# Gate rows and decay rows within the attention gate stage, clears waited for later, two tiles loaded early

## The chip, the cores and the metric

The kernel runs on one core of a Trainium2 chip. The metric is the device time of one launch in microseconds (us). Five engines run their own instruction streams and meet at semaphores: TensorE (PE, matmuls into PSUM), VectorE (DVE), ScalarE (ACT), GpSimd (POOL) and SyncE (SP). DMAs are issued from SP, ACT and POOL.

## The reference

One inference step of a hybrid backbone: 1024 latent tokens and 128 prompt tokens, width 1024, two layers. Every layer does this (cut to what matters here):

```
m = silu(cond) @ w_mod[l] + b_mod[l]           # shift, scale, gate
h = rms_norm(x, g_pre) * (1 + scale) + shift
x = x + gate * rms_norm(mixer_l(h), g_post)
```

The mixer of layer 0 is attention beside a gated linear recurrence (GLA) in chunks of 64 tokens; that of layer 1 is windowed attention beside a gated delta rule, run for four heads one after the other. Each branch's output is multiplied by the SiLU of its own gate projection, both go through one output projection. The delta rule needs, for each token and head, a decay `-exp(a_log) * softplus(a + dt_bias)`, its cumulative sums over a block and their exponentials. All data is 32-bit floating point.

## The kernel before, in words

The instruction streams are written out by hand, engine by engine, as stages: modulation, then for each layer the query/key/value projection (`qkv`), attention (`att`), the attention branch's gate (`gateA`), the recurrence (`gla` in layer 0, twelve delta stages in layer 1), its gate (`gateB`), and the output projection with the residual (`fin`). Nothing plans the order; it is the order in the code. Most stages end in `phase_end`: PE, ACT and DVE drain, count up a semaphore and wait until all three have. `stores_done` lets an engine also wait until SP has seen a stage's stores land.

**`gateA`.** For each of four blocks of 128 features the gate projection goes over the 1152 tokens in groups of 512, 512 and 128: 12 groups, n = 0 to 11. PE runs 8 accumulating matmuls for a group (`gateA_pe`, line 1038) into one of two PSUM banks, ACT applies SiLU (`gateA_act`, line 1056), DVE multiplies the attention output by it (`gateA_dve`, line 1068), and after each block SP stores 128 x 1152 values of it to `yA_gated` (`gateA_sp`, line 1081). Behind the 12 groups comes the residual's gate vector: `gates_pe` computes two rows (one for each of the two conditions) by 64 small matmuls (`rows_pe`, line 280) with weights that ACT loaded at the stage's start; `gates_dve` copies them to SBUF and adds the bias (lines 360 and 362); PE broadcasts them over 128 partitions (line 352); DVE multiplies by the post-norm weight into `gg` (line 365), which `fin` reads much later.

In layer 1 the stage also prepares the decays of the delta rule (`ab_...`). PE sums them over the blocks ahead of group 6 (`ab_sums_pe`, into PSUM banks 4 to 6); behind all 12 groups ACT takes their logarithm, copies and exponentials (`ab_sums_act`, lines 1803 to 1807), PE transposes them (line 1784), ACT copies the transposed rows (line 1809), and SP stores these to `decay_rows`, from where the delta stages read them back for each head. The attention gate's weights sit in one of two weight slots; PE's count `w_used` behind group 11 lets POOL load the next chunk into that slot (line 2320).

**`gla`.** DVE first clears the states and some buffers and counts `gla_zero`; SP then loads the initial states into them (`gla_in` counts 9 transfers). PE, ACT and DVE wait for these. PE's first work is a projection of queries and keys (`q_and_k`, line 1422), then a rank projection (line 1429) with weights of the chunk `bvr`.

**`fin` to `qkv`.** `fin_sp` stores the 9 tiles of the layer's result; behind the last store's landing and `phase_seen`, `qkv_sp` loads layer 1's input tiles 0 to 2 (`ada_load`, line 384) into three buffers `a_x`, then the cached keys (line 498) and values. `qkv_dve` waits for the cached keys (`qkv_in`) before it scales the first tile (line 411); ACT computes the tile's statistics before that (lines 393 to 397); PE then transposes the tile (line 427).

Of the kernel before, what the change touches and what calls it, by code (L numbers as in the profile page):

```python
# [23 lines left out]
D = 1024  # L24
# [4 lines left out]
NT = NS + 1  # L29
# [3 lines left out]
QW = 512  # L33
# [69 lines left out]
def backbone(nc, x_prompt, x_sample, c, cache_attn_k, cache_attn_v, state_gla, cache_swa_k, cache_swa_v,  # L103
# [5 lines left out]
    with ctx:  # L109
# [120 lines left out]
        MOD_AT = {"mod0": 7 * D, "gateA0": 0, "gateB0": NT * QW, "fin0": 3 * QW + 2 * D, "gateA1": 20 * D}  # L230
# [115 lines left out]

        def gates_pe(pe, l):
            rows_pe(pe, mod_weights(pe, f"gateA{l}"), 2).then_inc(sm("grow_ps"), 1)
            pe.wait_ge(sm("gate_rows"), l + 1)
            for cnd in range(2):  # L350
                for j in range(2):
                    mm = pe.matmul(ps[:, 4 + 2 * cnd + j, :], cst("sel", cnd, P)[0:2, :],
                                   grow[0:2, j * 512:(j + 1) * 512], start=True, stop=True)
            mm.then_inc(sm("gate_ps"), 1)

        def gates_dve(v, l):
# [5 lines left out]
            v.tensor_tensor(grow[0:2, :], grow[0:2, :], gb2[0:2, :], ALU.add).then_inc(sm("gate_rows"), 1)  # L362
            v.wait_ge(sm("gate_ps"), l + 1)
# [5 lines left out]
        NX = 3  # L369
# [92 lines left out]
        a_x = [ar_.take(D) for _ in range(NX)]  # L462
        a_xh = [ar_.take(D)]
        ar_ = Region(qr.at)
# [26 lines left out]
        def qkv_sp(sp, l, n):  # L491
            if l:
                phase_seen(sp, n)
            for t in range(NX):
                ada_load(sp, l, t)
# [530 lines left out]
        def gateA_pe(pe, l):  # L1026

            w = weights(pe, f"ga{l}")
            for n in range(12):
# [3 lines left out]
                if l == 1 and n == 6:  # L1033
                    ab_sums_pe(pe)
                if n >= 2:
                    pe.wait_ge(sm("gA_silu"), 12 * l + n - 1)
# [4 lines left out]
            if l == 1:  # L1041

                ab_rows_pe(pe)
            gates_pe(pe, l)
            phase_end(pe)

        def gateA_act(act, l):
# [9 lines left out]
            if l == 1:  # L1057
                ab_sums_act(act)
            phase_end(act)

        def gateA_dve(v, l):
# [7 lines left out]
            if l == 1:  # L1069
                ab_sums_dve(v)  # L1070
            gates_dve(v, l)
# [144 lines left out]
        def fin_sp(sp, l, n):  # L1216
            phase_seen(sp, n)
            for t in range(NT + 2):
# [8 lines left out]
                if t >= 2:  # L1227
                    u = t - 2
                    sp.wait_ge(sm("res_done"), NT * l + u + 1)
                    sp.dma_start(x_rows(1, u), f_o[u % 2]).then_inc(sm(f"y_stored{u % 2}"), 16)  # L1230
            for u in (NT - 1, NT - 2):
# [181 lines left out]
        def gla_pe(pe):  # L1413
            wqk = weights(pe, "bqk")
            pe.wait_ge(sm("gla_zero"), 1)
# [85 lines left out]
            wv = weights(pe, "bvr")  # L1501
            pe.wait_ge(sm("gla_in"), GLA_IN)
            rank_and_qk(0)
# [278 lines left out]
        def ab_rows_pe(pe):  # L1782
            pe.wait_ge(sm("ab_act"), 2)
            pe.transpose(ps[0:N72, 7, 0:P], c_gc, ident).then_inc(sm("ab_pe"), 1)
            pe.wait_ge(sm("ab_act"), 3)
# [14 lines left out]
        def ab_sums_act(act):  # L1800
# [6 lines left out]
            act.activation(c_dec, ps[:, 6, 0:N72], ACT.Exp).then_inc(sm("ab_act"), 1)  # L1807
            act.wait_ge(sm("ab_pe"), 3)
# [646 lines left out]
```

## Time and profile before

| what | value |
|---|---|
| device time, median of 3 (lowest, highest) | 2135.91 us (2133.51, 2136.01) |
| the profiled execution: its time, its span | 2138.68 us, 2136.9 us |
| mean granted TensorE clock | 0.937 of full |
| busy: PE, DVE, ACT, POOL | 88%, 44%, 35%, 15% |
| the chain that ended last: PE, issue, DVE, ACT, DMA | 67%, 7%, 7%, 4%, 4% |
| HBM traffic | 54 GB/s over the span |

One execution was profiled. Times in rows count from the start of its span. A row of the chain of waits is a piece of the work that ended last, with its start, its length and what it was: an engine's instructions by line, a transfer, an engine's sequencer (PEq, DVEq, SPq), or "issue", in which the engine waited for nothing that the profile shows. The granted clock is a share of 2.4 GHz; 0.50 is the lower level, 1.2 GHz.

### The profile page before, as it was taken

What the parts mean: (1) busy time and instruction counts of PE and PEld (TensorE: products, weight loads), DVE (VectorE), ACT (ScalarE), POOL (GpSimd) and SP (SyncE); (2) the same over time, 40 slices, a digit from 0 to 9 for tenths busy, and PEclk for the clock granted to TensorE, in tenths of its full rate; (3) what the DMA queues carried; (4) which work ended last, traced back from release to release, by engine and by line L of the source; (5) the groups of instructions that cost most, each with busy time, mean ns of one, the idle gap of its engine ahead of it and who ended that gap; (6) DMA issues with size and microseconds to landing.
All of it is one profiled execution on the core that took longest, in us unless ns stands there. A gap on an engine that the chain in (4) does not pass through costs nothing.

```text
span 2136.9 us, 29732 instructions
## 1 busy us (share of the span) xinstructions
PE 1890.4 (88%) x11988; PEld 1205.1 (56%) x11988; DVE 934.9 (44%) x1848; ACT 743.2 (35%) x1617; POOL 323.6 (15%) x323
## 2 busy tenths in 40 slices
PE   3996999897999989888996989898989988899898
PEld 1654444343555554576565654447758668486476
DVE  2676555002233364523455531156355463553533
ACT  2551444410222222421442452134344343442521
POOL 0000676800000000000000442003003030030000
PEclk8996999998999999999897999999989999999999
DMA  8001000032000025253102002111110110203132
GB/s 318 30 14 68 1 1 1 0 111 71 0 1 0 1 82 206 92 184 111 63 9 72 1 1 101 64 25 32 29 30 3 28 41 11 58 3 103 45 119 89
DMA packets 61578, 118.42 MB, mean 55 GB/s; under 512 B 5192, under 2 KB 28012, under 8 KB 61313
## 3 DMA queue, kind: packets, MB, share of 16 engines
q1 hardware_dynamic: 40321, 57.60, 8.4%
q0 software_dynamic: 8640, 33.75, 4.5%
q10 hardware_dynamic: 12480, 25.17, 3.3%
q8 instruction: 95, 1.56, 0.3%
q14 instruction: 42, 0.34, 0.1%
HBM read 96.47 MB, written 19.96 MB: 54 GB/s over the span
## 4 chain that ended last, share of the span: by engine, by line
PE 67%; issue 7%; DVE 7%; ACT 4%; DMA 4%; PEld 3%; POOL 3%; DVEq 2%; POOLq 1%; ACTq 1%; PEldq 0%; SPq 0%
PE ps L532 9%; PE ps L1038 6%; PE ps L1095 6%; PEld ps L1861 3%; PE ps L1422 3%; PE ps L1447 3%; PE ps L904 3%; PE ps L1262 3%; PE ps L1263 3%; PE ps L1264 3%; PE ps L866 2%; PE ps L889 2%; PE ps L1861 2%; DVE work L935 2%; POOL work L840 2%
## 5 line engine op out<-in xcount | busy, mean ns | idle before, releaser
L840 POOL TENSOR_TENSOR work<-gg,work 128x512 f32<-128x512 f32 (+3 forms) x208 | 227.2, 1112 | 213.0 <-ACT gg L1003 171.9
L935 DVE TENSOR_REDUCE work<-ps 128x1 f32<-128x512 f32 (+2 forms) x272 | 145.1, 563 | 124.1 <-PE ps L866 122.6
L1861 PE MATMUL ps<-hT,wring 128*128 128x512 f32 (+1 forms) x576 | 190.6, 493 | 8.0 <-SPq L2231 5.5
L532 PE MATMUL ps<-wring,hT 128*128 128x512 f32 (+2 forms) x576 | 194.0, 495 | 0.0
L1003 ACT ACTIVATE gg<-ps 128x512 f32<-128x512 f32 (+3 forms) x256 | 128.6, 517 | 147.5 <-PE ps L890 86.6
L1861 PEld LDWEIGHTS ps<-hT,wring 128*128 128x128 f32 x576 | 95.9, 193 | 104.0 <-issue 100.0
L532 PEld LDWEIGHTS ps<-wring,hT 128*128 128x128 f32 x576 | 109.5, 193 | 79.1 <-issue 71.0
L1038 PE MATMUL ps<-hT,wring 128*128 128x512 f32 (+1 forms) x384 | 130.4, 502 | 4.3 <-DVEq L184 4.3
L1095 PE MATMUL ps<-wring,hT 128*128 128x512 f32 x288 | 127.5, 606 | 4.3 <-SPq L1641 2.5
L866 PE MATMUL ps<-kA,qA 128*128 128x128 f32 (+3 forms) x336 | 115.5, 382 | 17.0 <-DVE window_r L923 5.8
L1262 PE MATMUL ps<-hT_r,f_yh 128*128 128x512 f32 x288 | 117.7, 409 | 7.7 <-DVE wring_r L1321 7.7
L889 PE MATMUL ps<-qA,kA 128*128 128x512 f32 (+3 forms) x256 | 109.6, 428 | 13.2 <-ACT gg L1003 9.9
L904 PE MATMUL ps<-gg,work 128*64 128x512 f32 (+3 forms) x512 | 120.4, 550 | 0.9 <-ACT gg L1003 0.9
L2320 POOL DMA_DIRECT2D wring<-in_w_in_odd x17 | 16.2, 959 | 681.3 <-PEq L1863 240.5
L1264 PE MATMUL ps<-hT_r,f_yl 128*128 128x512 f32 x288 | 115.5, 401 | 0.0
L866 PEld LDWEIGHTS ps<-kA,qA 128*128 128x128 f32 x336 | 71.8, 219 | 61.1 <-DVE work L935 42.7
L1038 PEld LDWEIGHTS ps<-hT,wring 128*128 128x128 f32 x384 | 65.1, 196 | 70.9 <-issue 63.9
L1095 PEld LDWEIGHTS ps<-wring,hT 128*128 128x128 f32 x288 | 55.7, 194 | 75.4 <-issue 75.4
L889 PEld LDWEIGHTS ps<-qA,kA 128*128 128x128 f32 x256 | 49.9, 195 | 84.3 <-ACT gg L1003 42.5
L890 PE MATMUL ps<-qB,kB 65*128 65x512 f32 (+3 forms) x256 | 95.2, 372 | 0.0
L1330 DVE SCALAR_TENSOR_TENSOR work<-ps,work,gg 128x1024 f32<-128x1024 f32 x18 | 23.1, 1284 | 145.7 <-ACT work L1305 145.7
L2320 POOL DMA_DIRECT2D wring<-in_w_in_even x6 | 5.3, 885 | 475.6 <-PEq L1450 254.7
(303 smaller groups left out, 3343.6 us busy)
## 6 DMA issues: line engine op xcount, KB each, us to landing
work<-in_w_mod ACTq DMA_DIRECT2D x10, 2048.0 KB, 13.1
work<-in_x_sample SPq DMA_DIRECT2D x16, 512.0 KB, 6.7
wring<-in_w_in_even POOLq DMA_DIRECT2D x4, 2048.0 KB, 9.4
out_y_sample<-work SPq DMA_DIRECT2D x16, 512.0 KB, 3.0
work<-out_y_sample SPq DMA_DIRECT2D x16, 512.0 KB, 4.9
wring<-in_w_in_odd POOLq DMA_DIRECT2D x3, 2048.0 KB, 8.7
wring<-in_w_in_odd POOLq DMA_DIRECT2D x12, 512.0 KB, 6.3
yA_gated<-work SPq DMA_DIRECT2D x8, 576.0 KB, 2.8
```

The lines of the kernel that those rows point to most:

```text
L532: mm = pe.matmul(ps[:, 2 * (t % 2) + b, 0:n], hT[:, k, t * P:(t + 1) * P], w[:, k, :], start=(k == 0), stop=(k == KD - 1))
L840: mm = pool.tensor_tensor(to, pT[2 * (i % 2) + j][:, 0:(qb - qa) * P], to, ALU.add)
L866: mm = pe.matmul(ps[:, unit_bank(l, h, m), i * P:(i + n) * P], qA[:, h, u * P:(u + 1) * P], kA[:, g, tiles[i] * P:(tiles[i] + n) * P], sta ...
L889: pe.matmul(s_, kA[:, h // 4, kt * P:(kt + 1) * P], qA[:, h, qa * P:qb * P], start=True, stop=False)
L904: mm = pe.matmul(ps[rows, 5 + N % 3, (qa - q0) * P:(qb - q0) * P], vv[:, pair // 2, kt, :], pT[2 * (i % 2) + j][:, 0:(qb - qa) * P], start ...
L935: v.tensor_reduce(dst, src, AX.X, ALU.max).then_inc(sm("mx_used"), 1)
L1003: act.activation(pT[2 * (i % 2) + j][:, 0:n], ps[:, ST_BANKS[j], 0:n], ACT.Exp, scale=0.125).then_inc(sm("p_done"), 1)
L1038: mm = pe.matmul(ps[:, n % 2, 0:m], w[:, k, b * P:(b + 1) * P], hT[:, k, o:o + m], start=(k == 0), stop=(k == KD - 1))
L1095: mm = pe.matmul(ps[:, t % 2, :], hT[:, k, t * P:(t + 1) * P], w[:, k, :], start=(k == 0), stop=(k == KD - 1))
L1262: pe.matmul(z, yh, w_high[j][:, k, :], start=(k == 0), stop=False)
L1264: mm = pe.matmul(z, yl, w_high[j][:, k, :], start=False, stop=(k == KD - 1))
L1861: mm = pe.matmul(ps[:, PROJ_BANK[n], 0:m], w[:, k, b * P:(b + 1) * P], hT[:, k, o:o + m], start=(k == 0), stop=(k == KD - 1))
```

## The change

- `gates_pe` and `gates_dve` are each split in two: the rows (`gate_rows_pe`, `gate_rows_dve`) and the broadcast with its products. Within the loop over the 12 groups PE computes the rows ahead of group 7 and broadcasts them ahead of group 10; DVE copies them behind its multiplication of group 6 and forms the products behind that of group 9.
- In layer 1, ACT's decay sums come behind the SiLU of group 6 and the copy of the transposed rows behind that of group 7 (`ab_rows_act`); PE's transpose comes ahead of group 8; DVE's part of the decays behind group 8. PE's wait for that copy stands ahead of the broadcasts in `gates_pe`.
- In `gla_pe` the wait for `gla_zero` moves from the first position to behind the first query/key and rank projections; the wait for `gla_in` moves behind the rank projection too.
- The buffers of input tiles 0 and 1 (`a_x`) move to the place of two residual buffers of `fin`; `fin_sp` of layer 0 loads layer 1's tiles 0 and 1 into them behind the store of tile 7, and `qkv_sp` of layer 1 starts with tile 2. The first modulation weights move down by 1024 columns.

```diff
@@ -227,7 +227,7 @@
         OUT_AT = NT * QW + KD * 1024 + D
         FIN_AT = OUT_AT + KD * 512
         NF = 3
-        MOD_AT = {"mod0": 7 * D, "gateA0": 0, "gateB0": NT * QW, "fin0": 3 * QW + 2 * D, "gateA1": 20 * D}
+        MOD_AT = {"mod0": 6 * D, "gateA0": 0, "gateB0": NT * QW, "fin0": 3 * QW + 2 * D, "gateA1": 20 * D}
 
         MOD_PART = {"mod0": (0, 2), "gateA0": (0, 4), "gateB0": (1, 0), "fin0": (1, 2), "gateA1": (1, 4)}
         MOD_ORDER = list(MOD_PART)
@@ -344,22 +344,28 @@
             sp.dma_start(gpost_b, g_post[l].partition_broadcast(P)).then_inc(sm("gate_in"), 16)
             sp.dma_start(gb2[0:2, :], b_mod[l, 2 * D:].partition_broadcast(2)).then_inc(sm("gate_in"), 16)
 
+        def gate_rows_pe(pe, l):
+            rows_pe(pe, mod_weights(pe, f"gateA{l}"), 2).then_inc(sm("grow_ps"), 1)
+
         def gates_pe(pe, l):
-            rows_pe(pe, mod_weights(pe, f"gateA{l}"), 2).then_inc(sm("grow_ps"), 1)
             pe.wait_ge(sm("gate_rows"), l + 1)
+            if l == 1:
+                pe.wait_ge(sm("ab_act"), 3)
             for cnd in range(2):
                 for j in range(2):
                     mm = pe.matmul(ps[:, 4 + 2 * cnd + j, :], cst("sel", cnd, P)[0:2, :],
                                    grow[0:2, j * 512:(j + 1) * 512], start=True, stop=True)
             mm.then_inc(sm("gate_ps"), 1)
 
-        def gates_dve(v, l):
+        def gate_rows_dve(v, l):
             v.wait_ge(sm("gate_in"), (32, 112)[l])
             v.wait_ge(sm("grow_ps"), l + 1)
             for q in range(4):
                 v.tensor_copy(grow[0:2, 256 * q:256 * q + 256], mod_quarter(2, q))
             v.drain()
             v.tensor_tensor(grow[0:2, :], grow[0:2, :], gb2[0:2, :], ALU.add).then_inc(sm("gate_rows"), 1)
+
+        def gates_dve(v, l):
             v.wait_ge(sm("gate_ps"), l + 1)
             for cnd in range(2):
                 v.tensor_tensor(gg[:, cnd, :].rearrange("p (a n) -> p a n", a=2), ps[:, 4 + 2 * cnd:6 + 2 * cnd, :],
@@ -459,8 +465,9 @@
         ck = qr.take(P)
         wqk = qr.take(128)
         ar_ = Region(at_qkv - 4 * T)
-        a_x = [ar_.take(D) for _ in range(NX)]
+        a_x = [Region(FIN_AT).take(D), Region(FIN_AT + D).take(D), ar_.take(D)]
         a_xh = [ar_.take(D)]
+        assert ar_.at <= FIN_AT and FIN_AT + 2 * D <= at_qkv
         ar_ = Region(qr.at)
         a_xh.append(ar_.take(D))
         a_junk = ar_.take(D)
@@ -491,7 +498,7 @@
         def qkv_sp(sp, l, n):
             if l:
                 phase_seen(sp, n)
-            for t in range(NX):
+            for t in range(2 * l, NX):
                 ada_load(sp, l, t)
             d = sm("qkv_in")
             kc, vc = ((cache_attn_k, cache_attn_v), (cache_swa_k, cache_swa_v))[l]
@@ -1032,16 +1039,18 @@
                     ab_pe(pe)
                 if l == 1 and n == 6:
                     ab_sums_pe(pe)
+                if l == 1 and n == 8:
+                    ab_rows_pe(pe)
+                if n == 7:
+                    gate_rows_pe(pe, l)
+                if n == 10:
+                    gates_pe(pe, l)
                 if n >= 2:
                     pe.wait_ge(sm("gA_silu"), 12 * l + n - 1)
                 for k in range(KD):
                     mm = pe.matmul(ps[:, n % 2, 0:m], w[:, k, b * P:(b + 1) * P], hT[:, k, o:o + m], start=(k == 0), stop=(k == KD - 1))
                 mm.then_inc(sm("gA_mm"), 1)
             pe.drain().then_inc(sm("w_used"), 1)
-            if l == 1:
-
-                ab_rows_pe(pe)
-            gates_pe(pe, l)
             phase_end(pe)
 
         def gateA_act(act, l):
@@ -1054,8 +1063,10 @@
                 if n >= 2:
                     act.wait_ge(sm("gA_done"), 12 * l + n - 1)
                 act.activation(g_sl[n % 2][:, 0:m], ps[:, n % 2, 0:m], ACT.Silu).then_inc(sm("gA_silu"), 1)
-            if l == 1:
-                ab_sums_act(act)
+                if l == 1 and n == 6:
+                    ab_sums_act(act)
+                if l == 1 and n == 7:
+                    ab_rows_act(act)
             phase_end(act)
 
         def gateA_dve(v, l):
@@ -1066,9 +1077,12 @@
                 v.wait_ge(sm("gA_silu"), 12 * l + n + 1)
                 y = yA[:, b, o:o + m]
                 v.tensor_tensor(y, g_sl[n % 2][:, 0:m], y, ALU.mult).then_inc(sm("gA_done"), 1)
-            if l == 1:
-                ab_sums_dve(v)
-            gates_dve(v, l)
+                if n == 6:
+                    gate_rows_dve(v, l)
+                if l == 1 and n == 8:
+                    ab_sums_dve(v)
+                if n == 9:
+                    gates_dve(v, l)
             phase_end(v)
 
         def gateA_sp(sp, l, n):
@@ -1228,6 +1242,11 @@
                     u = t - 2
                     sp.wait_ge(sm("res_done"), NT * l + u + 1)
                     sp.dma_start(x_rows(1, u), f_o[u % 2]).then_inc(sm(f"y_stored{u % 2}"), 16)
+                    if l == 0 and u == NT - 2:
+
+                        for x in range(2):
+                            sp.wait_ge(sm(f"y_stored{x}"), ym_count(0, x))
+                            ada_load(sp, 1, x)
             for u in (NT - 1, NT - 2):
                 sp.wait_ge(sm(f"y_stored{u % 2}"), ym_count(l, u))
 
@@ -1412,7 +1431,6 @@
 
         def gla_pe(pe):
             wqk = weights(pe, "bqk")
-            pe.wait_ge(sm("gla_zero"), 1)
 
             def tokens(t):
                 return slice(t * P, (t + 1) * P)
@@ -1499,8 +1517,9 @@
 
             q_and_k(0)
             wv = weights(pe, "bvr")
+            rank_and_qk(0)
+            pe.wait_ge(sm("gla_zero"), 1)
             pe.wait_ge(sm("gla_in"), GLA_IN)
-            rank_and_qk(0)
             gates(0)
             values(0)
             gate_sums(0)
@@ -1782,7 +1801,6 @@
         def ab_rows_pe(pe):
             pe.wait_ge(sm("ab_act"), 2)
             pe.transpose(ps[0:N72, 7, 0:P], c_gc, ident).then_inc(sm("ab_pe"), 1)
-            pe.wait_ge(sm("ab_act"), 3)
 
         def ab_act(act):
             act.wait_ge(sm("ab_pe"), 1)
@@ -1805,6 +1823,8 @@
             act.activation(c_eg, ps[:, 4, 0:N72], ACT.Exp)
             act.activation(c_er, ps[:, 5, 0:N72], ACT.Exp)
             act.activation(c_dec, ps[:, 6, 0:N72], ACT.Exp).then_inc(sm("ab_act"), 1)
+
+        def ab_rows_act(act):
             act.wait_ge(sm("ab_pe"), 3)
             act.activation(c_gcT[0:N72, :], ps[0:N72, 7, 0:P], ACT.Copy).then_inc(sm("ab_act"), 1)
 
```

## Rows read from the trace of the kernel before

**Rows 1.** The page, part 1: busy us (share) and instructions of PE.

```profile
PE 1890.4 (88%) x11988; PEld 1205.1 (56%) x11988; DVE 934.9 (44%) x1848; ACT 743.2 (35%) x1617; POOL 323.6 (15%) x323
```

**Rows 2.** Chain of waits, 494 to 560: start us, us, what.

```profile
493.74 5.65 PE ps L1038 x25
...
499.50 3.68 PE ps L280 x64
...
506.32 5.37 PE ps L352 x8
...
514.59 5.96 DVEq L1596
...
520.69 9.38 PE ps L1422 x16
530.07 1.88 PE ps L1429 x16
...
550.12 7.06 PE ps L1422 x16
```

**Rows 3.** Timeline, 425 to 540: start, us, engine, line, operation.

```profile
499.74 0.29 DVE L1068 TENSOR_TENSOR work<-work 128x128 f32<-128x128 f32 x1 [0.77 <-ACT work L1056]
499.74 0.90 POOL L2320 DMA_DIRECT2D wring<-in_w_in_even  x1 [69.72 <-PEq L1040]
```

**Rows 4.** SP's waits, 490 to 560, 1370 to 1420: us, times, longest.

```profile
SPq L1087 <- DMA yA_gated<-work: 3.5, 1, 3.5
...
SPq L1087 <- DMA decay_rows<-work: 5.3, 1, 5.3
```

**Rows 5.** DMA issues, 494 to 540, then page: KB, us to landing.

```profile
wring<-in_w_in_even POOLq DMA_DIRECT2D x1, 2176.0 KB, 11.3
...
work<-in_w_mod ACTq DMA_DIRECT2D x10, 2048.0 KB, 13.1
```

**Rows 6.** Windows: stretch, length, busy by engine, PE clock, DMA share, GB/s.

```profile
499.40:503.20 3.80, 3.63 (x64) 1.61 (x64) 0.29 (x1) 0.28 (x1) 0.90 (x1) 1.00 0.60 170
...
508.50:511.70 3.20, 3.18 (x4) 0.66 (x2) 0.00 (x0) 0.00 (x0) 0.00 (x0) 0.50 0.16 60
...
525.00:530.00 5.00, 5.00 (x13) 2.00 (x11) 0.00 (x0) 0.00 (x0) 0.00 (x0) 0.97 0.00 0
```

**Rows 7.** Chain of waits, 985 to 1030.

```profile
1010.83 0.34 SPq L384
...
1012.16 5.15 DMA work<-in_cache_swa_k
1017.33 0.76 DVE work L411
```

**Rows 8.** Timeline of ACT, 996 to 1026.

```profile
1010.53 1.28 ACT L2380 ACT_TABLE_LOAD   x1 [5.55 <-DVEq L184]
1014.50 1.06 ACT L393 ACTIVATE work<-work 128x1024 f32<-128x1024 f32 x1 [2.69 <-DMA work<-out_y_sample]
...
1016.08 0.20 ACT L397 ACTIVATE work<-work 128x1 f32<-128x1 f32 x1
```

**Rows 9.** Chain of waits, 1296 to 1400.

```profile
1340.68 31.10 PE ps L1038 x96
...
1372.10 1.28 ACT L1803
...
1375.60 0.44 PE ps L1784
...
1376.39 6.44 PE ps L280 x64
...
1385.98 7.21 PE ps L352 x8
...
1395.65 0.50 PEld ps L1861 x2
```

**Rows 10.** Timeline of DVE, 1371 to 1475.

```profile
1413.82 0.82 DVE L1959 TENSOR_SCALAR work<-work 128x1154 f32<-128x1154 f32 x1 [2.59 <-ACT work L1889]
```

## The prediction

> **What bounds the kernel now.** I read the page first: TensorE (PE) is busy 88% of the span [rows 1], so a microsecond counts where PE stands still. Then I read the chain of waits around the three places that the diff touches, the timeline beside it for what the other engines do there, and SP's own waits and the transfers for what could come next. The reader is to see three gaps.
>
> First, layer 0's gate stage ends in series: the last gate matmul ends at 499.39, the gate rows' matmuls run to 503.18, PE waits for VectorE until 506.32, broadcasts the rows until 511.69, and then waits until 520.69 while VectorE forms two products and clears the next stage's buffers [rows 2]. Second, after layer 0's last store has landed at 1010.81, SP issues three row loads and the cached keys, and VectorE does not scale the first tile before the keys land, at 1017.31 [rows 7]. Third, layer 1's gate stage ends like layer 0's, with two function table loads ahead: last gate matmul 1371.78, next stage's first weight load 1395.65 [rows 9]. After each gap PE works without such a stop again, so I carry what a gap loses to the end of the span.
>
> **Part 1, layer 0: gate rows inside, clears waited for later.** PE still runs the 64 row matmuls, 3.68 us at the full clock [rows 2], and the 8 broadcasts. These took 5.37 because the clock fell on the way (granted 0.50, the 1.2 GHz level, from 508.5) [rows 2, 6]. Inside the stage PE has not idled, so I take the full clock: a 512-column record costs 7.06 / 16 = 0.44, eight 3.5 [rows 2]. The gate matmuls then end at 499.39 + 3.7 + 3.5 = 506.6 (508.4 if the broadcasts stay at 5.37).
>
> VectorE's copies and addition (503.2 to 506.3 before) and its two products go between its multiplications. A 512-token group lasts 31.10 / 4.5 = 6.9 us, a 128-token one 1.7 (96 records are four of the first and two of the second) [rows 9]. The copies fall in group 7 and the products in group 10, both of 6.9, so I cost them at nothing. Without that cover PE would pay 3.1 for the copies. The row weights, issued at the stage's start, land in 13.1 us [rows 5], and group 7 starts some 40 us in.
>
> What is late next is the last block's store of the gated output. It was hidden under the tail, and every engine waits for it before the next stage. Its issue follows the last multiplication, at 500.03, 0.64 after the last matmul [rows 3]; an SP issue takes 0.34 [rows 7] and SP then waited 3.5 for the landing [rows 4]. So the stage ends at 506.6 + 0.64 + 0.34 + 3.5 = 511.1, and PE starts its first projection at 511.2 instead of 520.69. PE has idled 4.6 us by then, more than the 3.1 behind which the clock fell [rows 2, 6], so I leave this projection at its 9.38: 520.6, then the rank product's 1.88 gives 522.5 against 531.95.
>
> Three covers have to hold there. The second weight chunk is issued 0.35 us after the last matmul [rows 3] and lands 11.3 later [rows 5]: 518.3, needed at 520.6. The clears take 5.96 and a start of some 0.4 [rows 2], so they end at 517.6. The initial state is loaded behind the clears; the transfers were silent from 525.0 [rows 6], at most 4.45 after the clears' end at 520.55, so now by 522.0. If one is late, PE pays that lateness. Gain 9.5. At the low end, a stage end 1.5 later gives 8; at the high end, the state caps it at 531.95 - 522.0 = 9.9.
>
> The Trainium skill ("TensorE: Matmul & The Clock Gate", Part 1: The HAM clock gate) says that the array is at half clock by default, and that idling brings it back there. By it the projection is slow, as I have it; were the clock kept at 2.4 GHz, it would take the 7.06 of its later calls, and the state loads would cap the gain at 9.9.
>
> **Part 2, layer 1's first two tiles.** They are read in the final stage, after the residual of tile 7, from rows that have long been stored, into two buffers whose last readers are done. Their two issues stand on SP ahead of the last store, with some 10 us to spare: cost nothing. What is left behind the last store is one row load, the keys and the rest. VectorE waits for the keys before it scales, and that wait stays. The keys are now issued at 1010.83 + 0.4 instead of 1012.16. Before, three row loads and the keys took from 1010.83 to 1017.31, 6.5 us [rows 7]. I take the first row load as the price of a start: its statistics began at 1014.50, 3.7 after its issue, with two more loads behind it [rows 8]. So keys behind one load land between 3.0 and 5.0 after 1010.83; I take 3.4, just under that row, at 1014.2. The statistics would by then be ready: ScalarE is free at 1011.8 after its table load, plus 1.8 (1014.50 to 1016.28), makes 1013.6 [rows 8]. Scaling starts at 1014.2 instead of 1017.33: gain 3.1, ends 1.5 and 3.7 (statistics). The moved set-up weights and buffers of layer 0 issue the same instructions: nothing.
>
> **Part 3, layer 1's gate stage.** PE keeps the rows (3.7 at full clock, 6.44 at the lower before), the broadcasts (3.5 against 7.21) and one transpose, 0.44 [rows 9]. The gate matmuls end at 1371.78 + 3.7 + 3.5 + 0.4 = 1379.4. The decay sums on ScalarE move between two SiLUs and need the SiLU table again: from 1372.10 to 1376.39 everything took 4.3 [rows 9], a third table load adds 1.28 [rows 8], 5.6 in all. PE has the rows and group 7 meanwhile, 3.7 + 6.9 = 10.6. Hidden; if it were not, PE would stop for the excess.
>
> The end is again SP's. The last block's store is issued at 1380.0, and now the decay rows' store, which used to go out while the broadcasts were still to come, is queued behind it, at 1380.4. Its price is not in this situation in the trace. It took its issue and 5.3 us beside the next weights' load [rows 4]; the block's store took 3.5 at the start of such a load. From below the block's store ends the stage at 1383.9; from above 1380.4 + 0.34 + 5.3 = 1386.0. The issue now stands at the start of the weights' load and is nearer to the block's store, so I take 1384.9 and a start at 1385.0: gain 1395.65 - 1385.0 = 10.6. If this small store lands only when the weights' load does, as it may have before (issued when the row matmuls began, at 1376.4, and in at about 1382.0, 10.2 after the last gate matmul), the start is 1389.6 and the gain 6.0.
>
> The Trainium skill ("DMA: Bandwidth & Descriptors", Latency and other measured facts) puts a transfer's fixed cost at about 2 us. By that the small store would be in by 1382.7, the block's store would end the stage and the gain would be 11.7; the trace's 5.3 for 36 KB speaks against it here.
>
> Behind that, the decay rows are read back beside the rest of the weights' load. VectorE had 2.59 us of idle time between their use and the convolution [rows 10], so up to that much delay costs nothing.
>
> **Sum.** 9.5 + 3.1 + 10.6 = 23.2 us. The profiled execution took 2138.68, 2.8 above the median of 2135.91 (span 2136.9 and 1.8 around it); I take the sum off the median: 2112.7.
>
> **Rivals.** (A) The stage ends are later: the decay rows' store waits for the weights' load (gain 6.0 instead of 10.6). For: its 5.3 us. Against: it now stands near the front. Time 2117.3. (B) The early loads do nothing, since the keys decide: with their old 5.15 from an issue at 1011.2 they land at 1016.4, gain 0.9 instead of 3.1, time 2114.9. For: the wait for the keys stays; against: less stands ahead of them. (C) Slower: the row and broadcast matmuls, put into the stage, bring PE's clock down to 1.2 GHz for the groups behind them. The place is groups 7 to 11 of both layers, 3 x 6.9 + 2 x 1.7 = 24.1 us each at the full clock; the lower one doubles (7.21 against 3.5), so the price is 48 us in all and the time 2112.7 + 48 = 2161. It decides from 23 of these 48 us at the lower level. Against: the same row matmuls ran at a granted clock of 1.00 right behind gate matmuls [rows 6]. For: the broadcasts had a fall. The skill's page on the clock (A second HAM failure mode: psum-queue depth-cycling) has small idle gaps between groups that cycle through PSUM banks move the clock to and fro; this stage cycles between two.
>
> **How the numbers follow.** As forecast 0.73; A 0.13; B 0.08; C 0.03; covers that fail in a way not listed, costing most of the gain, 0.03. The ends of the three parts add up to gains of 8 + 1.5 + 6.0 = 15.5 and 9.9 + 3.7 + 11.7 = 25.3, so 2110.6 to 2120.4; with the median's own scatter (2133.5 to 2136.0) I take 2107 to 2121, which holds A and B and leaves out C. A change of 0.2%, 4.3 us, is about what can be told from none. Faster by more than that: 0.94; within: 0.03; slower: 0.03.
>
> **What would show it.** Right: row matmuls at about 3.7 and broadcasts at about 3.5 between the gate groups; PE idle about 4.6 us between layer 0's gate matmuls and the first projection, with SP waiting for the gated output's store; three table loads between two SiLUs of layer 1's stage with no PE idle beside them; the keys landing about 3.4 us after SP's first issue. Wrong: a granted clock of 0.50 among the gate groups, PE idle ahead of the rank product, a decay rows' store that takes longer than 5.6, or layer 1's delta stages that have grown by what the gate stage lost.

## The result and the profile after

| kernel | median of the runs (lowest, highest) | ratio to before, 95% interval |
|---|---|---|
| before | 2135.48 us (2130.82, 2136.64), 7 runs | |
| changed | 2119.22 us (2112.46, 2127.88), 7 runs | 0.993 [0.9915, 0.9945] |
| forecast | 2112.7 us, range 2107 to 2121 | |

The change is faster by 16.3 us between the medians; the forecast was 23.2. Over the seven runs of the changed kernel the mean granted clock goes from 0.946 in the shortest to 0.937 in the longest. The profiled execution took 2119.22 (span 2117.4, mean clock 0.942), 19.5 less than that of before. A second set of runs of the changed kernel gave 2117.81, 19.5 under its own runs of before.

The page of the changed kernel, PE's row; it answers to [rows 1]. PE does the same 11988 matmuls; what went is idle time and a little time at the lower clock:

```profile
PE 1886.0 (89%) x11988; PEld 1204.7 (57%) x11988; DVE 934.3 (44%) x1848; ACT 744.1 (35%) x1618; POOL 323.8 (15%) x323
```

**Layer 0's gate stage.** The chain of waits of the changed kernel, 470 to 560 (start us, us, what), answers to [rows 2]:

```profile
473.46 3.57 PE ps L280 x64
477.03 15.72 PE ps L1051 x48
492.75 3.74 PE ps L356 x8
496.49 10.40 PE ps L1051 x32
...
507.54 3.76 DMA yA_gated<-work
...
511.43 9.68 PE ps L1440 x16
521.10 1.88 PE ps L1447 x16
```

The rows (L280) and broadcasts (L356) now stand among the gate groups (L1051) without a gap. Behind the last group comes only the last block's store, and PE starts the next projection (L1440) at 511.43, 4.56 after the last gate matmul and 78.9 after the stage's first record at 432.54. The rank product (L1447) follows that projection at once: neither the weights, nor the clears, nor the state loads were late. One row is off: the last 32 matmuls took 10.40. Windows of the same kernel (stretch, length, busy PE, PEld, DVE, ACT, POOL, granted clock, DMA share, GB/s) show why:

```profile
473.40:477.00 3.60, 3.60 (x66) 1.62 (x65) 0.69 (x1) 0.60 (x1) 0.00 (x0) 1.00 0.02 5
492.70:496.20 3.50, 3.50 (x9) 1.38 (x8) 0.69 (x1) 0.60 (x1) 0.00 (x0) 0.99 0.00 0
496.30:499.60 3.30, 3.30 (x5) 1.51 (x5) 2.35 (x2) 0.00 (x0) 0.00 (x0) 0.51 0.00 0
499.80:506.80 7.00, 7.00 (x29) 4.01 (x27) 0.69 (x1) 0.60 (x1) 0.00 (x0) 1.00 0.00 0
1354.50:1358.10 3.60, 3.60 (x9) 1.38 (x8) 0.69 (x1) 0.60 (x1) 0.00 (x0) 1.00 0.00 0
1358.20:1367.00 8.80, 8.80 (x32) 4.81 (x32) 3.05 (x3) 0.60 (x1) 0.00 (x0) 1.00 0.00 0
```

Rows and broadcasts ran at the full clock, but right behind the broadcasts the clock was at the 1.2 GHz level for 3.3 us, with PE busy throughout (3.30 of 3.30). The last two rows are layer 1's stage in the same execution: the same broadcasts, no fall, and 8.8 for the same 32 matmuls.

**The first tiles of layer 1.** Chain of waits of the changed kernel, 985 to 1030; it answers to [rows 7]:

```profile
998.89 3.21 DMA out_y_prompt<-work
1002.12 0.33 SPq L390
1002.49 3.37 DMA work<-in_cache_swa_k
1005.88 0.77 DVE work L417
1006.78 1.96 PE ps L433 x8
```

SP issues one row load (L390) between the last store and the keys where there were three, and the keys land 3.74 after that issue (1002.12 to 1005.86). From the last store's issue to the first transpose (L433) it is 1006.78 - 998.89 = 7.89 us, where it was 10.52.

**Layer 1's gate stage.** Chain of waits, 1290 to 1400; it answers to [rows 9]:

```profile
1328.24 6.92 PE ps L1051 x16
1335.15 3.57 PE ps L280 x64
1338.72 7.06 PE ps L1051 x16
...
1354.55 3.63 PE ps L356 x8
1358.18 8.86 PE ps L1051 x32
...
1367.69 0.32 SPq L1095
1368.05 5.80 DMA decay_rows<-work
1373.96 0.50 PEld ps L1881 x2
```

The end of the stage is now the decay rows' store, not the block's. SP's waits, 1340 to 1420 (total us, times, longest), give that wait 5.4; they answer to [rows 4]:

```profile
SPq L1101 <- DMA decay_rows<-work: 5.4, 1, 5.4
```

ACT's timeline, 1318 to 1460, answers to [rows 8]: three table loads between two SiLUs, and then the SiLU of group 7 still waits 5.27 for PE. They are hidden.

```profile
1335.81 1.28 ACT L1821 ACT_TABLE_LOAD   x1
...
1337.49 1.28 ACT L1823 ACT_TABLE_LOAD   x1
...
1339.27 1.28 ACT L1065 ACT_TABLE_LOAD   x1
...
1345.82 0.60 ACT L1065 ACTIVATE work<-ps 128x512 f32<-128x512 f32 x1 [5.27 <-PE ps L1051]
```

VectorE's use of the decay rows still leaves idle time before the convolution (3.96 here, 2.59 in [rows 10]):

```profile
1393.51 0.82 DVE L1979 TENSOR_SCALAR work<-work 128x1154 f32<-128x1154 f32 x1 [3.96 <-ACT work L1909]
```

### The profile page after: what moved, and what is told of

Same layout as the page of the kernel before. It is cut to its first block, busy times and chain, and to the rows that moved or that the text cites. A ratio compares the mean times of both kernels' runs of the same rounds, so it can differ in the third digit from the quotient of the medians.

```text
span 2117.4 us, 29732 instructions
## 1 busy us (share of the span) xinstructions
PE 1886.0 (89%) x11988; PEld 1204.7 (57%) x11988; DVE 934.3 (44%) x1848; ACT 744.1 (35%) x1618; POOL 323.8 (15%) x323
## 4 chain that ended last, share of the span: by engine, by line
PE 65%; issue 9%; DVE 7%; DMA 4%; PEld 4%; ACT 4%; POOL 3%; DVEq 1%; POOLq 1%; PEldq 1%; ACTq 1%; SPq 0%
PE ps L539 9%; PE ps L1051 6%; PE ps L1109 6%; PEld ps L1881 4%; PE ps L1440 3%; PE ps L1465 3%; PE ps L911 3%; PE ps L1281 3%; PE ps L1283 3%; PE ps L1282 3%; PE ps L873 2%; PE ps L896 2%; DVE work L942 2%; POOL work L847 2%; PE ps L2109 2%
## 5 line engine op out<-in xcount | busy, mean ns | idle before, releaser
L1881 PE MATMUL ps<-hT,wring 128*128 128x512 f32 (+1 forms) x576 | 191.9, 496 | 13.1 <-SPq L1101 7.0
L1051 PE MATMUL ps<-hT,wring 128*128 128x512 f32 (+1 forms) x384 | 133.4, 508 | 4.3 <-DVEq L184 4.3
L896 PE MATMUL ps<-qA,kA 128*128 128x512 f32 (+3 forms) x256 | 109.2, 427 | 13.4 <-ACT gg L1010 10.6
L1051 PEld LDWEIGHTS ps<-hT,wring 128*128 128x128 f32 x384 | 65.5, 198 | 72.4 <-issue 65.4
```

What stands on the lines that cost most here:

```text
L896: pe.matmul(s_, kA[:, h // 4, kt * P:(kt + 1) * P], qA[:, h, qa * P:qb * P], start=True, stop=False)
L1051: mm = pe.matmul(ps[:, n % 2, 0:m], w[:, k, b * P:(b + 1) * P], hT[:, k, o:o + m], start=(k == 0), stop=(k == KD - 1))
L1881: mm = pe.matmul(ps[:, PROJ_BANK[n], 0:m], w[:, k, b * P:(b + 1) * P], hT[:, k, o:o + m], start=(k == 0), stop=(k == KD - 1))
```

## The experiments

Lengths of stretches in the profiled execution of each kernel, from the first record of one step on PE to the first of the next (us). (a) layer 0's projection and attention; (b) layer 0's gate stage to the recurrence's first gate matmul; (c) layer 0's `gateB` to layer 1's first projection; (d) layer 1's attention; (e) layer 1's gate stage to the first delta projection; (f) the same to the first matmul of the delta systems; (g) from there to layer 1's `gateB`. The change touches (b), (c), (e) and (f).

| kernel | a | b | c | d | e | f | g |
|---|---|---|---|---|---|---|---|
| before | 383.1 | 98.1 | 212.3 | 282.0 | 90.2 | 154.5 | 491.8 |
| changed | 382.7 | 91.0 | 210.1 | 280.6 | 81.3 | 147.0 | 492.9 |
| changed, again | 387.0 | 91.2 | 210.5 | 277.6 | 83.1 | 147.6 | 491.7 |
| gate work only | 387.1 | 97.8 | 213.8 | 281.0 | 81.4 | 147.0 | 492.7 |
| waits only | 383.1 | 91.6 | 212.5 | 277.8 | 90.3 | 154.7 | 496.5 |
| early tiles only | 386.9 | 98.2 | 206.7 | 277.5 | 90.2 | 154.6 | 496.4 |
| 128-row broadcasts | 387.1 | 88.2 | 209.7 | 281.0 | 80.3 | 144.3 | 494.7 |
| decay store first | 383.1 | 91.0 | 210.2 | 277.7 | 80.3 | 144.5 | 495.2 |
| no wait for keys | 383.1 | 91.1 | 209.3 | 281.6 | 81.3 | 147.0 | 495.5 |
| PE not waiting | 384.7 | 91.7 | 208.4 | 279.5 | 75.7 | 141.0 | 490.2 |
| before, 128 rows | 383.0 | 95.6 | 210.6 | 279.2 | 86.2 | 150.5 | 488.8 |
| four edits | 387.0 | 88.2 | 207.6 | 279.9 | 73.6 | 137.2 | 490.5 |

Read down a column: (b), (e) and (f) agree within 1 us between kernels with the same code there, except where the clock fell (83.1 against 81.3). The untouched stretches (a), (d) and (g) go up and down by 4 to 8 us whatever the kernel, and with them goes TensorE's granted clock. Windows of (g) in its shortest and its longest execution, before with 128 rows and the waits only, with the clock at 0.96 and at 0.94:

```profile
1449.20:1937.90 488.70, 441.56 (x6235) 350.76 (x6235) 250.40 (x574) 197.38 (x417) 76.28 (x89) 0.96 0.08 23
1449.80:1946.20 496.40, 449.13 (x6234) 357.05 (x6235) 250.49 (x574) 197.82 (x417) 76.46 (x89) 0.94 0.08 22
```

The busy times of VectorE, ScalarE and GpSimd are the same within 0.5 us; PE's differs by 7.6 of the 7.7. (d) goes the same way: 277.8 at 0.94 in the waits only, 282.0 at 0.92 in before. So steps are judged by (b), (e), (f) and rows, and medians serve for sums. A ratio r is worth (1 - r) x 2135.5 us.

**The change again.** No edit.

> The changed kernel once more, unchanged, for its scatter and for another trace. Theory (the clock's luck): the 16 us between its shortest and longest run (2112.5 to 2127.9) come from where TensorE's clock happens to fall; then instructions, waits and transfers off TensorE take the same times as in the first trace within 0.5 us, the median lies between 2114 and 2122, and a stretch that differs from the first trace by over 1 us shows a different granted clock. Rival (a transfer or wait that varies): the difference between the two traces sits in a wait of SP or in a transfer's landing, at full clock.

Measured: 2117.81 (2112.43 to 2125.87, 6 runs), ratio 0.9909 [0.9888, 0.9931]. The theory held: (a) is 4.3 longer than in the first trace, and it is the clock. In layer 0's attention, from 250 us on, it stood at the lower level at three more places; one window of this run and the same place in the first trace:

```profile
252.80:256.20 3.40, 3.24 (x8) 0.99 (x9) 0.10 (x1) 0.86 (x2) 1.22 (x2) 0.50 0.01 1
250.70:254.10 3.40, 3.22 (x13) 1.38 (x15) 0.12 (x1) 1.64 (x4) 1.72 (x3) 1.00 0.01 1
```

Part 1 repeats, 91.2 against 91.0. In layer 1's gate stage the clock fell this time, and the decay rows' wait was 5.9. Windows of this run, the stretch behind the broadcasts of layer 0 and of layer 1:

```profile
502.30:505.60 3.30, 3.30 (x5) 1.30 (x5) 2.13 (x2) 0.00 (x0) 0.00 (x0) 0.53 0.00 0
1362.40:1365.60 3.20, 3.20 (x5) 1.25 (x4) 0.91 (x1) 0.00 (x0) 0.00 (x0) 0.51 0.00 0
```

So whether the clock falls in layer 1 differs between executions of one kernel. In the six profiled executions with two-row broadcasts inside the stage it fell six times of six in layer 0 and three of six in layer 1.

**The gate work alone** (the changed kernel with the other two parts taken back; the edit is cut to the waits):

```diff
             wqk = weights(pe, "bqk")
+            pe.wait_ge(sm("gla_zero"), 1)
...
+            pe.wait_ge(sm("gla_in"), GLA_IN)
             rank_and_qk(0)
-            pe.wait_ge(sm("gla_zero"), 1)
-            pe.wait_ge(sm("gla_in"), GLA_IN)
```

> The kernel before with the gate rows and decay rows inside the gate stages only. Theory (the three parts add up, and the store ends the stage): layer 0's recurrence starts some 3 us earlier by the trace and then waits for the clears as before; layer 1's delta stages start 8.5 to 9.5 us earlier, counted from the stage's own start; in all 10 to 12 us faster, near 2124. Rival (later stages give it back): under 7 us.

Measured: 2128.82 (2123.02 to 2135.16, 12 runs), ratio 0.9968 [0.9953, 0.9982], 6.8 us, where 10 to 12 were expected. The miss is in layer 0, where some 3 us were expected and the gate work alone is worth next to nothing, 97.8 against 98.1: the tail is gone, but PE then waits for the clears, and the clock fell behind the broadcasts. In layer 1 all of part 3 is there (81.4, 147.0).

**The moved waits alone** (the kernel before with only the two waits of `gla_pe` moved):

```diff
-            pe.wait_ge(sm("gla_zero"), 1)
...
-            pe.wait_ge(sm("gla_in"), GLA_IN)
             rank_and_qk(0)
+            pe.wait_ge(sm("gla_zero"), 1)
+            pe.wait_ge(sm("gla_in"), GLA_IN)
```

> The kernel before with only the waits for the clears and for the state loads moved behind the first two projections of layer 0's recurrence. Theory (TensorE's wait was all for the clears): the first projection starts right behind the stage's end, 6.4 us earlier by the trace (514.3 for 520.7), and the gain is kept: 5.5 to 6.5 us, near 2129.5. Rival (the state loads cap it): TensorE waits behind the rank product for the loads and the gain is 3 to 4 us.

Measured: 2130.78 (2123.46 to 2135.18, 12 runs), ratio 0.9965 [0.9953, 0.9977], 7.5 us by the ratio and 6.5 by (b), as the theory had it. Most of part 1's gain is this edit. Each edit hides behind what the other leaves: with both, (b) is 91.0, only 0.6 less than with the waits alone. Without the clock's fall the gate work would bring more (see the 128-row kernel).

**The early tiles alone** (the kernel before with the two early loads and the moved buffers; the edit is cut to the loads):

```diff
+                    if l == 0 and u == NT - 2:
+                        for x in range(2):
+                            sp.wait_ge(sm(f"y_stored{x}"), ym_count(0, x))
+                            ada_load(sp, 1, x)
...
-            for t in range(NX):
+            for t in range(2 * l, NX):
                 ada_load(sp, l, t)
```

> The kernel before with only the two tiles of layer 1 loaded in layer 0's final stage. Theory (the keys decide, with less ahead of them): keys land 3.3 to 3.5 us after the first row load behind the last store is issued, instead of 6.5, scaling starts 2.5 to 3.1 us earlier, near 2132.5. Rival (nothing gained): the keys land 5 us after their own issue as before, under 1 us.

Measured: 2132.76 (2126.87 to 2137.03, 11 runs), ratio 0.9982 [0.9967, 0.9996], 3.8 us; by rows, from the last store's issue to the first transpose, 8.06 against 10.52, so 2.5. The keys landed 3.9 after the row load's issue (1015.36 - 1011.46), somewhat later than the 3.3 to 3.5 expected. The product of the three ratios is 0.9915 where the whole change gave 0.9909 and 0.993: within their intervals the parts add up.

**Broadcasts over 128 rows.** They contract 128 rows, 126 of them cleared, in place of two:

```diff
         def gateA_dve(v, l):
+            v.memset(grow, 0.0)
...
-                    mm = pe.matmul(ps[:, 4 + 2 * cnd + j, :], cst("sel", cnd, P)[0:2, :],
-                                   grow[0:2, j * 512:(j + 1) * 512], start=True, stop=True)
+                    mm = pe.matmul(ps[:, 4 + 2 * cnd + j, :], cst("sel", cnd, P),
+                                   grow[:, j * 512:(j + 1) * 512], start=True, stop=True)
```

> The changed kernel with its gate broadcasts multiplied over all 128 rows (the rows behind the first two hold zeros, cleared once by VectorE early in the stage) instead of over 2. Theory (the broadcasts bring the clock down): in layer 0 the granted clock stays 1.00 behind them, the last two groups of gate matmuls take 8.9 us instead of 10.4 to 10.6, and the stage's start to the recurrence's first projection takes 77.0 to 77.3 us instead of 78.9 to 79.1; about 2 us faster than the changed kernel in all. Rival (the clock falls for another reason, as the row matmuls or the time since the stage's start): it still falls to 0.50 within layer 0's last groups, and nothing is gained.

Measured: 2117.1 (2110.62 to 2122.87, 6 runs), ratio 0.9906 [0.9883, 0.9928], in the median no different from the change. But in the windows (layer 0's broadcasts, its last groups, layer 1's last groups) the clock stays at 1.00:

```profile
498.30:501.70 3.40, 3.40 (x9) 1.52 (x8) 0.69 (x1) 0.60 (x1) 0.00 (x0) 1.00 0.00 0
501.80:510.50 8.70, 8.70 (x33) 4.74 (x31) 3.05 (x3) 0.60 (x1) 0.00 (x0) 1.00 0.00 0
1360.30:1369.00 8.70, 8.70 (x33) 4.74 (x31) 3.05 (x3) 0.60 (x1) 0.00 (x0) 1.00 0.00 0
```

PE's first projection of the recurrence comes 77.0 after the stage's start, the forecast's figure, and (b) is 88.2, 9.9 less than before. No fall showed among the gate groups of any of the four stages that ran so (two here, two in the last kernel). Nothing else on PE differs, so in layer 0, where it fell six times of six with two rows and in neither of two with 128, the two-row broadcasts bring the fall. In layer 1 three of six against none of two is too little to tell.

In layer 1 the changed kernel's own profile had no fall among the groups, and (f) is 2.7 shorter all the same, 1.7 of it in the delta projection. PE's timelines of the changed kernel, of its second trace and of this kernel (idle time before in brackets):

```profile
1373.99 49.87 PE L1881 MATMUL ps<-hT,wring 128*128 128x512 f32 x144 [6.96 <-SPq L1101]
1378.89 48.65 PE L1881 MATMUL ps<-hT,wring 128*128 128x512 f32 x144 [7.43 <-SPq L1101]
1376.47 48.18 PE L1882 MATMUL ps<-hT,wring 128*128 128x512 f32 x144 [7.42 <-SPq L1102]
```

By windows the clock was at 0.50 for the first 6.2, 3.7 and 2.8 us of them. The other 1.0 lies in (e), whose first 6 us had a granted clock of 0.54 in the changed kernel and 0.72 here. So these 2.7 us are the clock at the stage's two ends, not a fall behind the broadcasts.

**The decay rows' store ahead of the last block's**:

```diff
                 sp.dma_start(yA_dram[b], yA[:, b, :]).then_inc(sm("yA_stored"), 16)
-            if l == 1:
-                sp.wait_ge(sm("ab_act"), 3)
-                sp.dma_start(gc_dram, c_gcT[0:N72, :]).then_inc(sm("c_gcT_stored"), 16)
+                if l == 1 and b == 2:
+                    sp.wait_ge(sm("ab_act"), 3)
+                    sp.dma_start(gc_dram, c_gcT[0:N72, :]).then_inc(sm("c_gcT_stored"), 16)
+            if l == 1:
                 sp.wait_ge(sm("c_gcT_stored"), 16)
```

> The changed kernel with the decay rows' store issued behind the third block's store instead of behind the last one's. Theory (this store ends layer 1's stage, with its 5.4 to 5.9 us): the stage then ends with the last block's store, which lands 3.9 us after its issue; from the stage's start to the first delta projection 79 to 79.5 us instead of 81.3. Rival (the next weights' load slows whatever is stored last): the block's store then takes over 5 us and the stage stays at 81.

Measured: 2111.58 (2107.79 to 2121.54, 6 runs), ratio 0.9897 [0.9871, 0.9923]. Chain of waits, 1352 to 1380:

```profile
1356.29 10.56 PE ps L1051 x32
...
1367.51 3.74 DMA yA_gated<-work
```

The block's store ends the stage now, and at 3.74 it is no slower, so the rival fails. From the end of the last multiplication to PE's first weight load it is 1371.36 - 1367.49 = 3.9, where it was 1373.96 - 1367.67 = 6.3: 2.4 us. The clock fell in this execution (10.56), which hides 1.7 of it in (e): 80.3, where 79 to 79.5 were expected. (f) is 2.5 shorter, but the delta projection gave 1.5 back (48.42 against 49.87, by the clock again), so 2.4 rests on the rows above.

Issued here at 1346.83, behind the third block's store and away from the weights' load, the decay rows' store is in by 1349.7, 2.9 later at most: the DMAs are silent from there on (DMA share 0.00 in the window).

```profile
1349.70:1352.00 2.30, 2.30 (x6) 0.95 (x5) 0.00 (x0) 0.00 (x0) 0.00 (x0) 1.00 0.00 0
```

**No wait for the cached keys in layer 1**:

```diff
-            v.wait_ge(sm("qkv_in"), qkv_in_count(l))
+            if l == 0:
+                v.wait_ge(sm("qkv_in"), qkv_in_count(l))
```

> The changed kernel without VectorE's wait for the cached keys ahead of layer 1's first tile (TensorE still waits for them before it turns them). Theory (the keys set the start, the statistics stand 1.1 us behind them): scaling starts 1.0 to 1.2 us earlier, counted from the last store's issue 5.9 us instead of 7.0. Rival (the tile's statistics or the buffer clear were last anyway): nothing moves.

Measured: 2116.81 (2112.84 to 2120.74, 6 runs), ratio 0.991 [0.9888, 0.9931]. VectorE's timeline, 997 to 1010:

```profile
1005.88 0.75 DVE L417 TENSOR_SCALAR work<-work 128x1024 f32<-128x1024 f32 x1 [0.30 <-ACT work L403]
```

The scaling now waits for ScalarE's statistics and starts 5.93 after the last store's issue (999.95) instead of 6.99: 1.1 us, too little for the medians to show. The keys were the last to arrive in the changed kernel; behind them the statistics are next.

**PE not waiting for the gate stage's stores** (what reads them waits for them by its own semaphores):

```diff
                 gateA_pe(pe, l)
-                stores_done(pe, f"gateA{l}")
```

> The changed kernel without TensorE's own wait for the gate stage's stores, in both layers (VectorE, ScalarE and SyncE keep theirs). Theory (the store's landing is a wait of the other engines as well): TensorE starts 4 to 6 us earlier, but in layer 0 it then stands at the state loads, which follow the clears on VectorE, so that only 0.5 to 1 us comes out there; in layer 1 the projections run ahead and ScalarE takes them 2 to 4 us earlier, as the decay rows then set the first convolution. In all 2 to 5 us faster than the changed kernel. Rival (TensorE is what counts): the whole 9 to 11 us come out.

Measured: 2113.56 (2109.15 to 2115.87, 5 runs), ratio 0.9896 [0.9874, 0.9918]. In layer 1 the first delta projection comes 5.6 earlier and the systems 6.0 earlier (141.0). In layer 0 nothing came of it (91.7), and not for the cause that I expected, the state loads. PE's waits, 500 to 545 (total us, times, longest):

```profile
PE ps L1447 <- DMA wring<-in_w_in_even: 4.1, 1, 4.1
```

The rank product stood for its weight chunk, the cover of part 1 that had held so far. And behind that idle time the clock was low; window of this run:

```profile
522.10:532.30 10.20, 8.63 (x22) 4.60 (x23) 0.69 (x1) 2.12 (x4) 0.00 (x0) 0.50 0.10 29
```

From the recurrence's first gate matmul to `gateB`, a stretch that the table leaves out, this execution took 281.4, the others 278.2 to 279.3. So in layer 0 the edit lost some 3 us here.

**The kernel before with 128-row broadcasts**, the edit of the 128-row kernel made in before:

```diff
-                    mm = pe.matmul(ps[:, 4 + 2 * cnd + j, :], cst("sel", cnd, P)[0:2, :],
-                                   grow[0:2, j * 512:(j + 1) * 512], start=True, stop=True)
+                    mm = pe.matmul(ps[:, 4 + 2 * cnd + j, :], cst("sel", cnd, P),
+                                   grow[:, j * 512:(j + 1) * 512], start=True, stop=True)
```

> The kernel before with its gate broadcasts over 128 rows (zeros behind the first two, cleared early in the stage). Theory (the broadcasts over two rows bring the clock down, not the 3.1 us of idling ahead of them): in layer 0 the 8 broadcasts take 3.4 to 3.6 us instead of 5.4, with the clock at 1.00 through them. Rival (the idling does it): the clock still falls during them, and they take over 5 us. In all 0 to 3 us faster than before.

Measured: 2130.04 (2121.49 to 2134.56, 10 runs), ratio 0.9974 [0.9958, 0.9989], 5.6 us, more than the 0 to 3 expected. Chains of waits, 490 to 535 and 1360 to 1402, PE's broadcasts of layer 0 and of layer 1:

```profile
506.02 3.71 PE ps L352 x8
...
1376.90 5.41 PE ps L352 x8
```

In layer 0 PE had idled 3.15 ahead of them, as in the kernel before, and they took 3.71 instead of 5.37 [rows 2] (5.4 and 5.3 in the waits only and the early tiles only). So there the idling alone does not bring the clock down, and the two rows are needed for it. In layer 1 they were slow with 128 rows too (5.41; 7.21 with two [rows 9]), behind idle stretches of 3.8 and 3.1 us between which the row matmuls already took 5.03: there the two rows are not the whole cause.

**Four edits together**: 128-row broadcasts, the decay store first, no wait for the keys, and PE not waiting for the stores in layer 1 alone:

```diff
                 gateA_pe(pe, l)
-                stores_done(pe, f"gateA{l}")
+                if l == 0:
+                    stores_done(pe, f"gateA{l}")
```

> The changed kernel with four things together: broadcasts over 128 rows, the decay rows' store behind the third block's, no VectorE wait for the cached keys, and in layer 1 alone no wait of TensorE for the gate stage's stores. Theory (each was the last wait where it stood): the clock stays up behind the broadcasts, layer 0's stage start to first projection 77.0 us, layer 1's stage start to the first matmul of the delta systems 6 to 9 us shorter than in the changed kernel, first tile scaled 1.1 us earlier; 8 to 12 us faster than the changed kernel, near 2107. Rival (they overlap): less than 5 us.

Measured: 2104.33 (2101.36 to 2114.96, 5 runs), ratio 0.9866 [0.9842, 0.989], against 0.993 [0.9915, 0.9945] and 0.9909 [0.9888, 0.9931] of the change. It is some 29 us under before and 13 to 15 under the changed kernel, where 8 to 12 were expected. The stretches give 2.8 for (b), 2.5 for (c) and 9.8 for (f), 15.1 in all; part of it is the clock (0.51 against full in the delta projection, below). Chain of waits, 488 to 535:

```profile
498.31 3.43 PE ps L356 x8
501.75 8.67 PE ps L1052 x32
...
511.06 3.77 DMA yA_gated<-work
...
514.96 8.80 PE ps L1443 x16
```

And PE's timeline of layer 1, 1350 to 1440 (idle time before in brackets):

```profile
1366.45 46.83 PE L1884 MATMUL ps<-hT,wring 128*128 128x512 f32 x144 [0.74 <-DVEq L184]
```

The delta projection starts 0.74 after the last gate matmul and takes 46.83. In the changed kernel it starts after 6.96 of idle time and takes 49.87, with a granted clock of 0.51 from 1370.1 to 1380.3. By these two traces an idle end of a stage costs its own length and about 3.0 behind it; by the second trace of the changed kernel (48.65) it is 1.8.

## Why the prediction was right, and where its terms were off

The order and the places were right: the same three gaps closed, by the steps named. The time came out 5 to 7 us above the forecast and within its range. All three parts came in short, so nothing cancelled; part 1 came in below its own low end of 8, and the range held because it was built to take in rivals A and B. By stretches the change is worth 7.1 (b) + 2.6 (rows of the tiles) + 8.9 (e) = 18.6, or 17.2 with the 7.5 of (f), against 23.2. Off the median of before that is 2116.9 to 2118.3; measured were 2119.22 and 2117.81. Two of the prediction's own signs of being wrong came: a granted clock of 0.51 among the gate groups, and a decay rows' store of 5.8 where 5.6 was the limit.

**Part 1, forecast 9.5, measured 7.1.** The step that failed: "Inside the stage PE has not idled, so I take the full clock". The rows (3.57) and the broadcasts (3.74 for 3.5) ran at it, but the groups behind did not: 10.40 where the same 32 took 8.86 in layer 1, some 1.6 us. The two-row broadcasts bring the fall, as the 128-row kernel shows, which meets the forecast start of 77.0. My reading of [rows 2, 6], that 3.1 us of idling had lowered the clock, was wrong for layer 0, as the kernel before with 128 rows shows. The store's 3.76 instead of 3.5 and the projection's 9.68 instead of 9.38 make 0.3 each. The three covers held; the rank product's weights landed 2.1 ahead of their use (518.98 for 521.10). That the last store and SP are late next was right; that the second weight chunk comes next after that is what the kernel without PE's wait found.

The prediction weighed here the Trainium skill's rule ("TensorE: Matmul & The Clock Gate", Part 1: The HAM clock gate) that idling brings the half clock back. This trace shows a fall with no idling at all ahead of it, 473.46 to 496.49 without a gap in the chain; for that fall the measurement decides against idling as the only cause.

**Part 2, forecast 3.1, measured 2.6.** The mechanism was right: the keys land earlier with two loads fewer ahead of them, and remain the last. Mis-sized was the landing, 3.74 for 3.4, within the bounds of 3.0 and 5.0.

**Part 3, forecast 10.6, measured 8.9 at the start of the delta projection and 7.5 at its systems.** The step that was off is "I take 1384.9": the decay rows' store was put at 4.5 behind its issue and took 5.8: its issue, 0.40, and a wait of 5.4 (5.5 to 6.0 in five other executions). The upper end, 0.34 + 5.3 with the wait of [rows 4], was the better value. The decay-first kernel shows what that store costs the stage, 2.4 us. The remaining 0.4 is in the stage itself: from its first record to its last gate matmul it grew by 8.1 (74.3 against 66.2), and 7.6 was counted. The clock's fall adds 1.7 where it comes, as in the second profile (83.1). Three table loads, copies and products cost nothing, as forecast. Not forecast was that 1.4 of the 8.9 is gone again by the systems. The delta projection takes 49.87 against 48.52 before, 1.35 longer, at the lower clock for its first 6.2 us. That is not simply the price of the longer idle time ahead of it (6.96): behind 7.43 in the second trace the projection took 48.65, and (f) kept 6.9 of the 7.1 of (e).

**The rivals.** A had the right suspect, the decay rows' store, but not its mechanism: it landed at 1373.85, 5.8 after its issue, and not 10.2 after the last gate matmul, so 1.3 of its 4.6 us came. Nor did it wait for the weights' load, whose last transfer landed at 1377.27; but away from that load the same store took 2.9 at most (the decay-first kernel), so beside that load it is slower. B did not come: the keys took 3.74, not their old 5.15. C came in small: the broadcasts in the stage do lower the clock, for 3.3 us and 1.6 to 1.7 us of price each (6.8 us once), not for the groups' whole 24 us.

**Open.** The untouched stretches (a), (d) and (g) move by 4 to 8 us with the granted clock, and bound what a median of a few runs can tell here; why the clock falls at a place in one execution and not in another was not settled. Why it falls behind the broadcasts always in layer 0 and half the time in layer 1 is open too, as is the fall in layer 1 of the kernel before with 128 rows.

## What to carry to other kernels

When a stage's tail is moved into its body, the next cover in line is usually a store: price a small store behind a larger one by the trace's own wait for it, not by the larger one's. Look at the clock right behind the moved work as well as during it, since matmuls over few rows can leave it low for the full-size ones that follow. And the clock behind a gap differs between executions (2.8 to 6.2 us at the lower level here), so measure to a mark further on, not only to the gap's end, and in more than one trace, before a gain is called kept or lost.

## What the runs showed of the hardware

- Eight matmul records of 128x512 (four calls in the code) that contract only two rows, back to back with full-size ones, were followed in nine of twelve stages by some 3.3 us (6.8 in one) at a granted clock of about 0.5, with PE busy before and during it. Contracting 128 rows, mostly zeros, there was no fall in four stages, and the eight took 3.43, where the two-row ones took 3.63 at the full clock.
- A store of 36 KB beside a weights' load kept SP waiting for 5.4 to 6.0 behind its issue in six executions; away from the load it was in within 2.9 of its issue's start. The store of 576 KB, where it is the last one, keeps SP waiting for 3.4 (4.3 in the four-edit kernel). The Trainium skill ("DMA: Bandwidth & Descriptors", Latency and other measured facts) gives a fixed cost of about 2 us; the trace comes near it for the small store by itself (2.9 at most) and not beside a weights' load.
- PE idle for 6.96 us at a stage's end left the clock at 0.51 until 1380.3, 6.3 us into the next projection, whose 144 matmuls then took 49.87 instead of 46.83. Behind 7.43 and 7.42 us of idle time in two other executions it was low for 3.7 and 2.8 us of the projection, which took 48.65 and 48.18.
